# Reordered loads at the front of a hybrid decoder layer on eight cores

## The chip, the cores and the metric

One Trainium2 chip, all eight cores. Every core runs the same program on its own slice of the batch, and no core talks to another. The metric is the device time of the slowest core in microseconds (us). A matmul runs on TensorE (PE), element-wise work on VectorE (DVE), ScalarE (ACT) and GpSimd (POOL); SyncE (SP) issues most plain loads and stores and the transposes that are done by DMA, POOL issues the loads that convert float32 to bfloat16 on the way.

## The reference, cut to what matters

One layer of a decoder is applied to eight prompts of 2048 tokens and to 128 short samples of 8 tokens; a core has one prompt and 16 samples. All arrays are float32 outside, D is 1024.

```python
mod = silu(c) @ w_ada + b_ada                     # six sections: sh1, sc1, g1, sh2, sc2, g2
h = rmsnorm(x, norm_pre_mix) * (1 + sc1) + sh1
zq, zf, zi, zg, zu, zv = split(h @ w_in)          # 512 columns each
oa, s_new = hgrn2_mixer(zq, zf, zi, zg, ...)      # per token: S = diag(f) S + k v^T, o = S^T q; k = 1 - f
v = layernorm(gelu(zv), ln_g, ln_b)               # spatial gating within 128 positions
ob = gelu(zu) * (tril(w_s) @ v + b_s)
x = x + g1 * rmsnorm(concat(oa, ob) @ w_out)
h2 = rmsnorm(x) * (1 + sc2) + sh2
x = x + g2 * rmsnorm((silu(h2 @ w_gate) * (h2 @ w_up)) @ w_down)
```

Outputs are the new x of prompts and samples, the final recurrent states, and the normalised v rows of the last chunk.

## The kernel before, in words

The prompt of a core is cut into 16 tiles of 128 tokens (numbers 1 to 16), four tiles to a group (groups 1 to 4); the samples are tile 0. In the names of the norms, "0" stands for group 1, "1" for group 2, "2" for group 3.

A group's x is loaded (`load_group`), its squares are summed on ACT (`norm_squares`), its 1/rms made on POOL (`norm_rstd`), it is scaled on DVE (`scale`, L1030), transposed on PE in 32 pieces (`trc`, L651) and shifted and scaled by the conditioning on ACT (`modulate`) into hT. The matmuls with w_in are made by head for zq and zf (L492), by token tile for zi, zv, zu and zg (L461).

The order of every engine is written out by hand: PE's in `pe_order`, the others' in five programs, `pe_program`, `act_program`, `dve_program`, `pool_program` and `sp_program`. Each engine runs its program in order, and waits are on semaphores (`Ev` objects; `wait_ge(*e.by(key))` waits until an event of that key has happened). A wait holds back everything behind it on the same engine.

**The front** (up to about 117 us) is what comes ahead of the rounds: constants, the first two sections of w_ada (`ada`), group 1's norm and transposes, all heads of f and q of group 1, then zi, zv, zu of tiles 1 to 4, then group 2's transposes, then zg of tiles 1 to 4, and the first two quarters of the section g1 of w_ada (`adq`). The other four sections of w_ada come in 16 quarters, each a load of 512 KB as written and a small matmul.

**The rounds** 8 to 24 follow. A round makes f and q of one head of the next group, the four token projections of one tile, and finishes one older tile m: scores (`sc`), spatial mix (`spt`), state update (`ds`, L529), output (`o`, L541). Round 8 finishes tile 1; round 9 finishes tile 2 and projects tile 1 with w_out (`wo`). For the state update the keys of the tile are scaled on POOL (`keys`, L1466 and L1467, into kx and kf) and kf is transposed by DMA into ktok (`keys_transposed`, L1683), ahead of `ds`. The mixer's output oab is transposed by DMA into oabT (`mixed_transposed`, L1690), ahead of `wo`.

**The loads around the change.** POOL issues on one queue (q0, the one called software_dynamic): four chunks of w_ada (1 MB each as written), four half-sections of w_in for f and q (512 KB), four sections of w_in for zi, zv, zu, zg (1 MB). Quarters 0 and 1 come after the first `value_gain`, 2 and 3 after the second, the whole of w_out (2 MB as written, L1554) after the third together with keys(1), quarter 4 after the fourth. Quarters 5 and 6 come at the end of round 8. SP issues on another queue (q1, hardware_dynamic): vectors, c, x of group 1, then behind a wait for the `ada` matmuls w_spatial (tile wsraw, in mt) and the two layernorm vectors lng and lnb spread over 128 partitions, lnb after lng has landed; then, after zi of tile 1, x of group 2; then the transpose of the first keys; then, after zg of tile 1, the residual's x of tiles 1 and 2; then x of group 3.

`value_gain(1)` on POOL (L1490) and the four Bias instructions on DVE (L1259) wait for both of lng and lnb:

```python
                if i == 1:
                    e.wait_ge(*l_ln.all())
                e.tensor_tensor(out=vln(i), in0=gv[:], in1=lng[:], op=ALU.mult).then_inc(*e_vl.at(i))
```

On POOL `norm_rstd("1")` stands behind `value_gain(1)`; on DVE `scale("1")` stands behind Bias; on ACT the second `spatial_values` and the four `spatial_gate` stand behind the wait for `value_gain(1)`. In round 9 DVE multiplies the first half of w_out by a per-partition gain (L1289) once w_out has landed, and `wo` of tile 1 waits for that.

Of the kernel before, what the change touches and what calls it, by code (L numbers as in the profile page):

```python
# [11 lines left out]
D = 1024  # L12
# [163 lines left out]
def build_nc():  # L176
# [17 lines left out]
    with ExitStack() as es:  # L194
        T = lambda name, shape, dt: es.enter_context(nc.sbuf_tensor(name, shape, dt))
        Ev = lambda name, keys, step=1: Events(nc, es, name, keys, step)
# [119 lines left out]
        l_adq = [Ev("ld_adq%d" % k, [q for n, q in enumerate(QUARTERS) if n % 5 == k], 16) for k in range(5)]  # L316
        WP = [(F_, 0), (Q_, 0), (F_, 1), (Q_, 1), I_, V_, U_, G_]
        l_win = {k: Ev("ld_win%d" % n, [0], 16) for n, k in enumerate(WP)}
        l_wo = Ev("ld_wo", [0], 16)
        l_wd = [Ev("ld_wd%d" % k, (2 * k, 2 * k + 1), 16) for k in range(NJ // 2)]  # L320
        l_blk = [Ev("ld_blk%d" % k, [b for n, b in enumerate(BLOCKS) if n % NRING == k], 16) for k in range(NRING)]
        slot_of = {b: n % NRING for n, b in enumerate(BLOCKS)}
# [118 lines left out]
        def pe_program(e):  # L441
# [123 lines left out]
            def project_out(i):  # L565
                take("wo", i)
                e.wait_ge(*l_oT.by(i))
                if i == 1:
                    e.wait_ge(*e_suD.by("gw"))
                for half in range(2):  # L570
                    i_ = project(pp[3][:, half * 512:(half + 1) * 512], lambda kc: oabT[:, kc, :], lambda kc: wO[:, kc * D + half * 512:kc * D + (half + 1) * 512])
                i_.then_inc(*e_wo.at(i))
# [428 lines left out]
        def dve_program(e):  # L1001
# [274 lines left out]
            for R in ROUNDS:  # L1276
                s, r, v, gh, m, x = of_round(R)
                units = UNITS_AT.get(R, [])
                seqs = SEQ_AT.get(R, [])
                if m is not None:  # L1280
                    masked(m)
                    mixed(m)
                if r == 2 and s in NORM_OF_SLOT:
                    scale(NORM_OF_SLOT[s], range(2, 4))
                if v is not None:
                    scan(*gh)
                if R == 9:
                    e.wait_ge(*l_wo.by(0))
                    e.tensor_scalar(out=wO[:, 0:4 * D], in0=wO[:, 0:4 * D], scalar1=gnh[:, 0:1], scalar2=None, op0=ALU.mult).then_inc(*e_suD.at("gw"))  # L1289
                if R == 21:  # L1290
                    mask_keys(0)
                    product(units[0])
                    value_rows(0)
                for j in seqs[0:1]:
                    sequence(j)
                if m is not None:
                    state(m)
                if v is not None:
                    invert(*gh)
                if R >= EARLY:  # L1300
                    post_norm("m", x)
                if m is not None:
                    gated_outputs(m)
                if R == 9:
                    decay_q(*gh)
                if x is not None and R < EARLY:
                    post_norm("m", x)
                if R == 21:
                    for u, j in zip(units[1:], seqs[1:]):
                        product(u)  # L1310
                        sequence(j)
                        if u == units[2]:
                            scale(("B", 1))
                            shift(("B", 1))
                elif R > 21:
                    product(units[0])
                    for u, j in zip(units[1:], seqs[1:]):
                        sequence(j)
                        product(u)
                if R == 16:  # L1320
                    scale("S1")
                if v is not None:
                    if R != 9:
                        decay_q(*gh)
                    stats(v)
                    gate(v)
                    if r == 1 and s in NORM_OF_SLOT:
                        scale(NORM_OF_SLOT[s], range(2))
                    normed_values(v)
                    if R == 20:  # L1330
                        scale(("B", 0))
                        shift(("B", 0))
                    if R == 18:
                        sample_gain("S1")
                    for q in QUARTERS_AT.get(R, ()):
                        quarter(*q)
                if R == 19:
                    value_rows(v)
# [29 lines left out]
        def pool_program(e):  # L1368
# [15 lines left out]
            def load_quarter(n):  # L1384
                sec, k = QUARTERS[n]
                e.dma_start(out=adq_at[n], in_=w_ada[sec * 4 + k]).then_inc(*l_adq[n % 5].at((sec, k)))
# [54 lines left out]
            def decay_k(g, h):  # L1441
                e.wait_ge(*e_Pi.by((g, h)))
                e.wait_ge(*e_k.by((g, h)))
                if h == 0 and g >= 3:
                    e.wait_ge(*e_sc.by(4 * (g - 2)))
                    e.wait_ge(*e_kf.by(4 * (g - 2)))
                elif g == 2 and h == 0:
                    e.wait_ge(*e_adq.by((2, 1)))
                out = qkS[:, 512:1024] if g == 0 else kd_of(g, h, 0, 512)
                e.tensor_tensor(out=out, in0=kb_of(g, h)[:], in1=Pi[:], op=ALU.mult).then_inc(*e_kd.at((g, h)))  # L1450
# [78 lines left out]
            def load_pair(kind, p):  # L1529
                e.dma_start(out=wI_k(kind)[:, p * 2048:(p + 1) * 2048], in_=w_in[kind, :, p * 2048:(p + 1) * 2048]).then_inc(*l_win[kind, p].at(0))  # L1530

            def load_cols(k):
                e.dma_start(out=wI_k(k), in_=w_in[k]).then_inc(*l_win[k].at(0))

            load_pair(F_, 0)
            load_pair(Q_, 0)
            load_pair(F_, 1)
# [1 line left out]
            norm_rstd("0")  # L1539
            for k in (I_, V_, U_, G_):  # L1540
                load_cols(k)
            for h in range(4):
                second_half(1, h)
                decay_k(1, h)
            for i in (1, 2, 3, 4):
                if i == 2:
                    norm_rstd("1")
                value_rstd(i)
                value_gain(i)
                if i < 3:  # L1550
                    load_quarter(2 * i - 2)
                    load_quarter(2 * i - 1)
                elif i == 3:
                    e.dma_start(out=wO[:].rearrange("p (k n) -> p k n", k=4), in_=w_out.rearrange("p (k n) -> p k n", k=4)).then_inc(*l_wo.at(0))  # L1554
                else:
                    load_quarter(4)
                if i == 3:
                    keys(1)
            for R in ROUNDS:
                s, r, v, gh, m, x = of_round(R)  # L1560
                if R != 20:
                    blocks_upto(UP_FIRST.get(R, 0))
                if m is not None:
                    gated_mix(m)
                if v:
                    second_half(*gh)
                if R >= EARLY:
                    out_rstd("m", x)
                if m is not None:
                    output_rstd(m)  # L1570
                if x is not None and R < EARLY:
                    out_rstd("m", x)
                if R == 16:
                    norm_rstd("S1")
                if v is not None:
                    decay_k(*gh)
                if R < 23:
                    keys(R - 6)
                if R == 20:
                    keys(0)  # L1580
                    norm_rstd(("B", 0))
                    blocks_upto(UP_FIRST[R])
                if v is not None:
                    value_rstd(v)
                    value_gain(v)
                if x is not None:
                    residual("m", x)
                if R == 21:
                    norm_rstd(("B", 1))
                if 8 <= R <= 13:  # L1590
                    for n in range(5 + 2 * (R - 8), min(7 + 2 * (R - 8), 16)):
                        e.wait_ge(*e_adq.by(QUARTERS[n - 3]))
                        load_quarter(n)
                if R == 18:
                    sample_shift("S1")
                if r == 0 and s in NORM_OF_SLOT:
                    norm_rstd(NORM_OF_SLOT[s])
                blocks_upto(UP_LAST.get(R, 0))
# [38 lines left out]
        def sp_program(e):  # L1637
# [63 lines left out]
            e.dma_start(out=vecs_sb, in_=vecs).then_inc(*l_vecs.at(0))  # L1701
            e.dma_start(out=csb, in_=call).then_inc(*l_c.at(0))
            load_group("0")
            e.wait_ge(*e_ada.by(0))
            e.dma_start(out=wsraw, in_=wspat).then_inc(*l_ws.at(0))
            for k, (dst, row) in enumerate(((lng, R_LNG), (lnb, R_LNB))):
                if k == 1:
                    e.wait_ge(*l_ln.by(0))
                e.dma_start(out=dst[:], in_=bass.AP(vecs.tensor, row * 128, [[0, 128], [1, 512]])).then_inc(*l_ln.at(k))
            e.wait_ge(*e_zi.by(1))  # L1710
            load_group("1")
            keys_transposed(1)
            e.wait_ge(*e_zg.by(1))
            load_x("x", 1)
            load_x("x", 2)
            e.wait_ge(*e_trc.by(("1", 7)))
# [147 lines left out]
```

## Time and profile before

| | us |
|---|---|
| median of 3 runs | 958.18 (942.89 to 1054.59) |
| profiled execution, its own time | 938.99 |
| its span on the slowest core (core 3) | 937.5 |
| spans of all cores | 918.8 to 937.5 |
| PE busy | 827.1 (88%) |
| DVE busy | 421.0 (45%) |
| POOL busy | 363.9 (39%) |
| ACT busy | 298.3 (32%) |

The span is the time from the first to the last instruction of a core. Busy shares are means over the whole span; the front, which is an eighth of it, has other shares than the rest. Of the q0 and q1 queues, the page gives packets and bytes and the share of the time of the core's 16 DMA engines.

### The profile page before, as it was taken

What the parts mean: (1) busy time and instruction counts of PE and PEld (TensorE: products, weight loads), DVE (VectorE), ACT (ScalarE), POOL (GpSimd) and SP (SyncE); (2) the same over time, 40 slices, a digit from 0 to 9 for tenths busy, and PEclk for the clock granted to TensorE, in tenths of its full rate; (3) what the DMA queues carried; (4) which work ended last, traced back from release to release, by engine and by line L of the source; (5) the groups of instructions that cost most, each with busy time, mean ns of one, the idle gap of its engine ahead of it and who ended that gap; (6) DMA issues with size and microseconds to landing.
All of it is one profiled execution on the core that took longest, in us unless ns stands there. A gap on an engine that the chain in (4) does not pass through costs nothing.

```text
span 937.5 us, 15273 instructions; the slowest of 8 cores (918.8 to 937.5 us)
## 1 busy us (share of the span) xinstructions
PE 827.1 (88%) x4836; PEld 417.8 (45%) x4836; DVE 421.0 (45%) x630; ACT 298.3 (32%) x614; POOL 363.9 (39%) x456
## 2 busy tenths in 40 slices
PE   0496859896899897778999999999999999999994
PEld 0442524453454465334444444444455555554442
DVE  1175457984989976876531412133322222221111
ACT  2252444563457455433222311122111111110100
POOL 3122445764668776734230631234411111002332
PEclk9798879998999998999999999999999999999998
DMA  8999683698445338699887697646554444301322
GB/s 180 172 171 191 109 207 63 133 188 166 100 108 168 86 80 201 161 251 230 210 156 129 110 163 121 136 147 190 165 88 69 68 70 68 61 1 55 125 90 90
DMA packets 80655, 123.69 MB, mean 132 GB/s; under 512 B 44337, under 2 KB 44465, under 8 KB 79938
## 3 DMA queue, kind: packets, MB, share of 16 engines
q0 software_dynamic: 20528, 49.82, 33.7%
q1 hardware_dynamic: 60050, 72.89, 27.1%
q8 instruction: 42, 0.69, 0.3%
q14 instruction: 35, 0.29, 0.1%
HBM read 139.86 MB, written 22.81 MB: 174 GB/s over the span
## 4 chain that ended last, share of the span: by engine, by line
PE 60%; DMA 18%; DVE 10%; issue 5%; POOL 3%; ACT 2%; SPq 1%; POOLq 0%; DVEq 0%; ACTq 0%
PE pp L461 38%; PE pp L629 17%; DMA xa<-xp 5%; DMA wI<-w_in 4%; DMA ktok<-kf 3%; PE pp L492 2%; DVE Pi L1100 2%; DMA x1d<-xr 2%; DVE xa L1030 1%; DMA Gbc<-s 1%; DMA o_vp<-Pi 1%; DMA o_ss<-Gbc 1%; DVE Pb L1078 1%; DVE Sst L1146 1%; DMA tg<-s 1%
## 5 line engine op out<-in xcount | busy, mean ns | idle before, releaser
L461 PE MATMUL pp<-hT,qk 128*128 128x512 bf16 x880 | 201.8, 384 | 3.0 <-DVE Gbc L1231 1.2
L461 PEld LDWEIGHTS pp<-hT,qk 128*128 128x128 bf16 x880 | 85.8, 99 | 104.1 <-issue 10.9
L461 PE MATMUL pp<-wI,hT 128*128 128x512 bf16 x512 | 117.1, 383 | 4.7 <-DVE qk L1117 3.3
L724 ACT ACTIVATE junk<-pp 128x128 bf16<-128x128 f32 (+1 forms) x102 | 53.6, 525 | 206.7 <-PE pp L629 135.6
L1208 DVE SCALAR_TENSOR_TENSOR mt<-pp,rm,Gbc 128x1024 f32<-128x1024 f32 x34 | 42.5, 1251 | 123.6 <-POOL rm L1400 123.6
L1503 POOL TENSOR_TENSOR xr<-mt,xr 128x1024 f32<-128x1024 f32 x34 | 82.7, 2431 | 34.9 <-DVE mt L1208 32.6
L1240 DVE TENSOR_TENSOR wI<-Pi,pp 128x512 bf16<-128x512 f32 x45 | 30.9, 687 | 124.7 <-ACT Pi L880 124.7
L1240 DVE TENSOR_TENSOR wI<-Pb,pp 128x512 bf16<-128x512 f32 x43 | 29.6, 687 | 114.4 <-ACT Pb L880 114.4
L461 PEld LDWEIGHTS pp<-wI,hT 128*128 128x128 bf16 x512 | 50.2, 99 | 66.9 <-issue 10.0
L461 PE MATMUL pp<-wO,oabT 128*128 128x512 bf16 x272 | 65.6, 397 | 8.2 <-DMA oabT<-oab 6.4
L1525 POOL DMA_DIRECT2D qk<-w_gate x33 | 18.6, 564 | 136.2 <-PE pp L461 136.2
L880 ACT ACTIVATE Pi<-pp 128x512 f32<-128x512 f32 (+1 forms) x55 | 29.6, 539 | 130.2 <-PE pp L461 130.1
L1398 POOL TENSOR_SCALAR rm<-ssm 128x1 f32<-128x1 f32 x34 | 9.3, 274 | 152.0 <-ACT junk L724 151.1
L629 PE MATMUL pp<-vx,wI 128*128 128x512 bf16 x288 | 67.4, 379 | 0.0
L880 ACT ACTIVATE Pb<-pp 128x512 f32<-128x512 f32 (+1 forms) x55 | 29.0, 527 | 118.3 <-PE pp L461 118.3
L492 PE MATMUL pp<-hT,wI 128*128 128x512 bf16 x256 | 63.3, 397 | 1.0 <-DVE vx L1164 1.0
L629 PE MATMUL pp<-wO,wI 128*128 128x512 bf16 x256 | 60.5, 379 | 0.0
L1100 DVE RECIPROCAL Pi<-Pb 128x512 f32<-128x512 f32 x17 | 56.8, 3344 | 4.8 <-DMA o_vp<-Pi 4.8
L651 PE MATMUL pp<-ident,xa 128*128 128x128 f32 x160 | 28.1, 331 | 32.5 <-DVE xa L1030 24.9
L461 PEld LDWEIGHTS pp<-wO,oabT 128*128 128x128 bf16 x272 | 26.8, 101 | 40.9 <-issue 14.4
L629 PEld LDWEIGHTS pp<-vx,wI 128*128 128x128 bf16 x288 | 28.2, 98 | 34.0
L724 ACT ACTIVATE junk<-xa 128x1024 bf16<-128x1024 f32 x32 | 33.7, 1054 | 27.6 <-DMA xa<-xp 25.3
(256 smaller groups left out, 1264.1 us busy)
## 6 DMA issues: line engine op xcount, KB each, us to landing
x1d<-xr SPq DMA_DIRECT2D x17, 512.0 KB, 3.9
xr<-x1d SPq DMA_DIRECT2D x17, 512.0 KB, 3.7
qk<-w_gate POOLq DMA_DIRECT2D x33, 256.0 KB, 5.4
xa<-xp SPq DMA_DIRECT2D x16, 512.0 KB, 19.2
xr<-xp SPq DMA_DIRECT2D x16, 512.0 KB, 4.7
xa<-x1d SPq DMA_DIRECT2D x16, 512.0 KB, 5.0
yp<-xr SPq DMA_DIRECT2D x16, 512.0 KB, 2.6
qk<-w_up POOLq DMA_DIRECT2D x22, 256.0 KB, 6.6
```

Of the source, the lines that this page charges most:

```text
L461: i_ = e.matmul(out, lhsT=lhs(kc), rhs=rhs(kc), start=(kc == 0), stop=(kc == 7))
L492: i_ = e.matmul(out, lhsT=head_w(kind, h, kc), rhs=hT[:, buf_of(g), kc, :], start=(kc == 0), stop=(kc == 7))
L629: i_ = e.matmul(pr[:, half * 512:(half + 1) * 512], lhsT=act_at(j, part, c0, 128), rhs=wd_at[j][:, half * 512:(half + 1) * 512], start=(j ...
L651: i_ = e.transpose(out=out[:, t * 128:(t + 1) * 128], in_=xa[:, t, c * 128:(c + 1) * 128], identity=ident[:])
L724: e.activation(out=junk[:, 0:n], in_=src, func=AF.Square, scale=scale, accum_out=acc).then_inc(*out_ev[0].at(out_ev[1]))
L880: e.activation(out=tf[n % 2][:, 0:w], in_=bank(fills["gu", u][0][0])[:, 0:w], func=AF.Silu).then_inc(*e_si.at(u))
L1030: e.tensor_scalar(out=xa[:, t, :], in0=xa[:, t, :], scalar1=rp[:, k, t:t + 1], scalar2=None, op0=ALU.mult).then_inc(*e_xs.at((p, t)))
L1100: e.reciprocal(out=Pi[:], in_=Pb[:]).then_inc(*e_Pi.at((g, h)))
L1208: e.scalar_tensor_tensor(out=mt[:], in0=pr[:, :], scalar=rm[:, 0:1], in1=Gbc[:, smp, :], op0=ALU.mult, op1=ALU.mult).then_inc(*e_mt.at((ki ...
L1240: e.tensor_tensor(out=act_at(u[1], u[2], 0, n), in0=tf[k % 2][:, 0:n], in1=bank(fills["gu", u][0][1])[:, 0:n], op=ALU.mult).then_inc(*e_ac ...
L1503: e.tensor_tensor(out=xr[:, b, :], in0=mt[:], in1=xr[:, b, :], op=ALU.add).then_inc(*(e_x1 if kind == "m" else e_y).at(i))
L1525: e.dma_start(out=ring[k % NRING], in_=(w_gate if w == "gate" else w_up)[j]).then_inc(*l_blk[k % NRING].at((sg_, j, w)))
```

## The change

- SP: w_spatial, and now directly behind it the four loads of group 2's x, go out after the last transpose of group 1; lng and lnb follow behind them as before (lnb after lng has landed). The waits for zi and zg of tile 1 are gone.
- POOL: five quarters of w_ada are issued directly behind w_in, after a wait for the `ada` matmuls; none is left in the loop over tiles 1 to 4. keys(1) comes ahead of that loop.
- POOL: w_out is loaded in two halves in round 8, one behind the output's 1/rms of tile 1, one behind keys(2). The gain of round 9 waits for the first half, `wo` of tile 1 for the second too.

```diff
+            def load_out(half):
+                e.dma_start(out=wO[:, half * 4 * D:(half + 1) * 4 * D].rearrange("p (k n) -> p k n", k=2), in_=w_out[:, half * 4 * D:(half + 1) * 4 * D].rearrange("p (k n) -> p k n", k=2)).then_inc(*l_wo[half].at(0))
...
             for k in (I_, V_, U_, G_):
                 load_cols(k)
+            e.wait_ge(*e_ada.by(0))
+            for n in range(5):
+                load_quarter(n)
             for h in range(4):
                 second_half(1, h)
                 decay_k(1, h)
+            keys(1)
             for i in (1, 2, 3, 4):
...
                 value_rstd(i)
                 value_gain(i)
-                if i < 3:
-                    load_quarter(2 * i - 2)
-                    load_quarter(2 * i - 1)
-                elif i == 3:
-                    e.dma_start(out=wO[:].rearrange("p (k n) -> p k n", k=4), in_=w_out.rearrange("p (k n) -> p k n", k=4)).then_inc(*l_wo.at(0))
-                else:
-                    load_quarter(4)
-                if i == 3:
-                    keys(1)
...
                 if m is not None:
                     output_rstd(m)
+                if R == 8:
+                    load_out(0)
...
                 if R < 23:
                     keys(R - 6)
+                if R == 8:
+                    load_out(1)
...
             load_group("0")
-            e.wait_ge(*e_ada.by(0))
+            e.wait_ge(*e_trc.by(("0", 7)))
             e.dma_start(out=wsraw, in_=wspat).then_inc(*l_ws.at(0))
+            load_group("1")
             for k, (dst, row) in enumerate(((lng, R_LNG), (lnb, R_LNB))):
                 if k == 1:
                     e.wait_ge(*l_ln.by(0))
                 e.dma_start(out=dst[:], in_=bass.AP(vecs.tensor, row * 128, [[0, 128], [1, 512]])).then_inc(*l_ln.at(k))
-            e.wait_ge(*e_zi.by(1))
-            load_group("1")
             keys_transposed(1)
-            e.wait_ge(*e_zg.by(1))
             load_x("x", 1)
             load_x("x", 2)
```

Further, `l_wo` becomes a list of two events; DVE's gain in round 9 waits for `l_wo[0]`, and `project_out(1)` on PE additionally for `l_wo[1]`.

## Rows read from the trace of the kernel before

**Rows 1.** The page's first line: the profiled span

```profile
span 937.5 us, 15273 instructions; the slowest of 8 cores (918.8 to 937.5 us)
```

**Rows 2.** Timeline of PE, 40 to 150 us: start, duration, what, [idle before]

```profile
42.95 3.65 PE L651 MATMUL pp<-ident,xa 128*128 128x128 f32 x16 [1.43 <-ACT hT L763]
...
81.40 7.08 PE L461 MATMUL pp<-wI,hT 128*128 128x512 bf16 x32
94.43 0.45 PE L651 MATMUL pp<-ident,xa 128*128 128x128 f32 x1 [5.95 <-DVE xa L1030]
...
115.08 1.89 PE L461 MATMUL pp<-wI,hT 128*128 128x512 bf16 x8 [0.99 <-DVE vx L1164]
127.77 0.59 PE L529 MATMUL pp<-vx,ktok 128*128 128x128 bf16 x4 [10.80 <-DMA ktok<-kf]
...
128.57 3.52 PE L492 MATMUL pp<-hT,wI 128*128 128x512 bf16 x8
...
142.84 0.39 PE L529 MATMUL pp<-vx,ktok 128*128 128x128 bf16 x4
...
145.51 1.90 PE L492 MATMUL pp<-hT,wI 128*128 128x512 bf16 x8
149.24 1.02 PE L461 MATMUL pp<-wO,oabT 128*128 128x512 bf16 x4 [1.82 <-ACT Gbc L869]
```

**Rows 3.** Chain of waits, 60 to 130 us: start, duration, what

```profile
64.45 26.09 DMA xa<-xp
...
108.28 19.24 DMA ktok<-kf
```

**Rows 4.** DMA issues: tensor, queue, count, KB, median us to landing

```profile
mt<-wspat SPq DMA_DIRECT2D x1, 256.0 KB, 9.7
lng<-vecs SPq DMA_DIRECT2D x1, 256.0 KB, 17.6
lnb<-vecs SPq DMA_DIRECT2D x1, 256.0 KB, 14.1
```

**Rows 5.** Queues in 0:45, 20:45, 65:80, 223:229, 135:136 us: packets, MB, share

```profile
q0 software_dynamic: 1464, 5.61, 76.3%
...
q0 software_dynamic: 1100, 4.18, 102.5%
...
q0 software_dynamic: 241, 1.79, 81.0%
q1 hardware_dynamic: 250, 0.72, 21.1%
...
q0 software_dynamic: 227, 0.86, 88.0%
q1 hardware_dynamic: 216, 0.06, 6.7%
...
q1 hardware_dynamic: 521, 0.14, 84.3%
```

**Rows 6.** Timeline of POOL, 60 to 150 us

```profile
81.03 1.26 POOL L1490 TENSOR_TENSOR vx<-gv,lng 128x512 bf16<-128x512 f32 x1 [0.86 <-DVE gv L1177]
...
92.37 1.05 POOL L1400 TENSOR_TENSOR rp<-rp,nhalf 128x4 f32<-128x4 f32 x1
...
107.15 1.06 POOL L1467 TENSOR_TENSOR kf<-qk,PK 128x512 bf16<-128x512 bf16 x1
...
131.22 1.05 POOL L1400 TENSOR_TENSOR ro<-ro,nhalf 128x4 f32<-128x4 f32 x1
...
139.59 0.64 POOL L1386 DMA_DIRECT2D xS<-w_ada  x1
```

**Rows 7.** Timeline of SP's DMA issues, 60 to 150 us

```profile
134.08 1.52 SPq L1690 DMA_TRANSPOSE oabT<-oab  x1
136.69 1.17 SPq L1683 DMA_TRANSPOSE ktok<-kf  x1
```

**Rows 8.** Timeline of DVE, 60 to 150 us

```profile
81.07 2.08 DVE L1259 TENSOR_SCALAR Bias<-lnb,rowsum,colv 128x128 f32<-128x128 f32 x4 [0.18 <-DVE rowsum L1255]
```

More of the change, by code:

```diff
@@ L318, in build_nc @@
         l_win = {k: Ev("ld_win%d" % n, [0], 16) for n, k in enumerate(WP)}
-        l_wo = Ev("ld_wo", [0], 16)
+        l_wo = [Ev("ld_wo%d" % half, [0], 16) for half in range(2)]
         l_wd = [Ev("ld_wd%d" % k, (2 * k, 2 * k + 1), 16) for k in range(NJ // 2)]
@@ L569, in project_out @@
                     e.wait_ge(*e_suD.by("gw"))
+                    e.wait_ge(*l_wo[1].by(0))
                 for half in range(2):
@@ L1287, in dve_program @@
                 if R == 9:
-                    e.wait_ge(*l_wo.by(0))
+                    e.wait_ge(*l_wo[0].by(0))
                     e.tensor_scalar(out=wO[:, 0:4 * D], in0=wO[:, 0:4 * D], scalar1=gnh[:, 0:1], scalar2=None, op0=ALU.mult).then_inc(*e_suD.at("gw"))
```

## The prediction

> **What bounds the kernel now.** I read the page's first line for the span to work against [rows 1], then PE's timeline over the front, since PE is busy for 88% of the span and what the front can give are the holes in PE. The reader should see three there [rows 2]. PE ends zu of tiles 1 to 4 at 88.5 (81.40 + 7.08) and idles 5.95 us until group 2's first transpose at 94.43. It ends zv of tile 5 at 117.0 (115.08 + 1.89) and idles 10.80 us until the first state update at 127.77. And it waits 1.82 us ahead of w_out's first matmul at 149.24. The chain of waits names two transfers behind the large holes [rows 3]: a tile of group 2's x, issued at 64.45, takes 26.09 us, and the transpose of the first keys, issued at 108.28, takes 19.24 us. The list of DMA issues, read next, shows that small loads suffer too: 256 KB take 9.7, 17.6 and 14.1 us [rows 4].
>
> **Why they take so long.** The queues by window say it [rows 5]. From 20 to 45 us q0 alone moves 4.18 MB with its share at 102.5%: 0.167 MB per us, the DMA engines full. From 65 to 80 us, with both queues active, q0 sends 241 packets and q1 250; from 223 to 229 us, 227 and 216, although q1's are then pieces of 0.06 MB / 216, under 300 bytes, of a transpose. So the queues take turns packet by packet whatever the size, and a transpose of many small pieces crawls until q0 is empty; afterwards it runs at 521 packets per us. Each queue works in order. That is my model for what follows.
>
> The Trainium skill (DMA: Bandwidth & Descriptors, Queues, rings and completion order) agrees that each DMA engine takes turns between queues, but says it drains a whole packet of about 9 to 17 descriptors at a turn. By that rule a transpose would get by in a tenth of the turns; the equal counts above speak against it, and it is rival B.
>
> **Step 1: group 2's x goes out early.** It is issued at 46.6, when group 1's last transpose ends (42.95 + 3.65) [rows 2], instead of 62.8. Up to 45 us q0 has moved 5.61 MB [rows 5] of the 10.49 MB of its loads up to zg's section, so 4.88 MB are left. w_spatial needs some 4 us to its first packet (its 9.7 us less some 6 us for 128 packets in turns) [rows 4], so at 50.5 about 3.96 MB or 483 pieces of 8 KB are left. w_spatial's 128 packets take turns with them (7 us, to 57.5), then x's 512: 355 at 15/250 = 0.061 us a pair (to 79) and 157 beside the new quarters' 4 KB pieces at about 0.037 (0.0227 for such a piece alone, 0.014 more for one of q1): x lands at about 85, not 90.5. w_in lands no later than now, since w_spatial and lng no longer take turns with its first half-sections. So x gains only some 5 us.
>
> **Step 2: lng and lnb are late.** They stand behind x now. lng takes another 128 x 0.037 = 4.7 us (90); then lnb is issued, 4 us to its first packet and 4.7 in turns with the last quarters: 98.5. Ends: 78, if x and the two vectors ran at q1's own speed and needed no more than the times of rows 4 after it; 113, if x landed at 90.5 as now, lng 8.4 later (17.6 less the 9.2 that w_spatial ahead of it took) and lnb 14.1 after that. I take 98.5: the packet counts of rows 5 are the nearest. The value gain on POOL at 81.03 [rows 6] and Bias on DVE wait for lnb. From lnb's landing it is 1.26 for the gain, 1.42 for the norm's two small operations (the second is 92.37 + 1.05), and 1.0 to the first transpose (94.43 less 93.42): 3.9 with the gaps. Transposes start at 102.4 instead of 94.43: **+8.0**. Behind these waits on ACT stand the gelu of tile 2 and the four of zu, ready 4 us after lnb, in time.
>
> **Step 3: POOL's order.** keys(1) ahead of the loop costs the first value gain 2.1 us, hidden behind lnb. Taken out of the loop, its two operations (the second is 107.15 + 1.06 [rows 6]), w_out's issue and the quarters' give 0 to 2.1 us to the fourth tile's gain and zg's gates; I take 0.8: **-0.8**. The five quarters' issues (0.6 us each) fall at about 42 to 45, where POOL would idle. The quarters reach PE long before their use.
>
> **Step 4: the first keys.** Their transpose goes out behind lnb's issue at about 90, is in SBUF by about 103 and is wanted at 124: the 10.80 us go: **-10.8**. After such a hole eight matmuls took 3.52 us (128.57) instead of 1.90 (145.51) [rows 2]; step 5 opens another hole, so I count nothing. Group 2's and the residual's x come earlier and wait for nobody. The state update is at 124.2, 3.6 us earlier.
>
> **Step 5: w_out in round 8.** In times of before: the output's 1/rms ends at 132.27 [rows 6]; the first half goes out then, its packets at about 134.3; the second at 136.6, behind keys(2); quarters 5 and 6 at about 140.2 (139.59 now, plus 0.65 for the second issue). So q0 is busy with 3.15 MB / 0.167 = 18.9 us, until 153.2. SP issues oab's transpose at 134.08 and the second keys' at 136.69 [rows 7]; at 256 bytes these are 1024 and 512 pieces. q0 has 128 + 128 + 256 pieces in that time, so 1024 are left, 2 us more: 155.2. The second state update is wanted at 142.84 [rows 2]. PE then does what stood between it and w_out's matmul, to 147.4 (145.51 + 1.90), 4.6 us: 159.8 instead of 149.24. **+10.5**; the 1.82 us of idle time vanish in it. Ends: 0, if the transposes win, and +14, if w_out's pieces are 4 KB and slow. w_out itself lands at 141 and 148, in time for the gain and for tile 1.
>
> **Sum.** +8.0 - 0.8 - 10.8 + 10.5 = +6.9 us on the profiled execution's own 938.99 (span 937.5): 945.9. After the front PE is nearly full, so a shift there passes to the end. The median of the runs shown, 958.18, stands 19 above that execution, their lowest, 942.89, 3.9 above; for a timed run I take 945.9 + 3.9 = 950.
>
> **The rivals**, on the profiled footing:
> - A, the sum: 945.9. Chance 0.54. Its own range with lnb at 92 to 106 and +4 to +14 at step 5: 933 to 957.
> - B, transposes are not held up by q0: step 5 costs nothing and 1.6 us of slow matmuls go: 938.99 - 3.6 - 1.6 = 933.8. For it: most keys' transposes in the rounds are quick; against it: rows 5. 0.14.
> - C, lng and lnb come by 81, where Bias runs now (81.07) [rows 8]: transposes start at 88.5, -5.9 instead of +8.0; step 5 stays: 932.0. It needs q1 to win over q0 from 50 to 80, against rows 5. 0.10.
> - D, B and C together, all as the new order is written: 938.99 - 5.9 - 0.8 - 10.8 - 1.6 = 919.9, just over 2%. 0.09.
> - E, slower: the vectors at 113, the upper end of step 2. Every microsecond after 98.5 is one of PE at the transposes: +21.4, 960.4. From 110.4 on this is over 2%. For it: lnb's 14.1 us now under the same load; against it: the quarters run out about 97. 0.13.
>
> The Trainium skill (DMA: Bandwidth & Descriptors, Anatomy of one DMA) prices a load at about 2 us plus its bytes at 436 GB/s; by that lnb would take 2.6 us and the sum would be C's, but rows 4 have 14.1 us for it.
>
> **Numbers.** Within 2% is about what a measurement of this kernel can tell from no change. A, B and C lie within it, 0.78, of which I give 0.01, A's upper edge, to slower: same 0.77, faster 0.09 (D), slower 0.14 (E and that edge). The range goes on the timed footing from C's 932 to E's 960.4 with the 3.9, and a few microseconds more as the median shown stands higher still: 931 to 968; D and the worst of E are outside.
>
> **What would show it.** Step 1: x of group 2 landing at 80 to 90, w_in not later. Step 2: Bias and the value gain held until 95 to 100 by a DMA of lnb, transposes about 4 us behind. Step 4: no DMA wait at the first state update. Step 5: a wait of some 12 us at the second, by ktok, with q0 full of w_out. I am wrong if lnb lands before 85 or the second keys land within 5 us of their issue.

## The result, and the profile after

The changed kernel takes 969.18 us at the median of 4 runs (962.78 to 1045.87); the kernel before, run beside it, 950.53 (941.75 to 1054.59). The ratio is **1.0232**, with a 95% interval of 1.0178 to 1.0287: slower by 2.3%, with an interval that begins a little below 2%, where 950 us and "within 2%" had been forecast. The profiled execution took 964.09 us. (Ratios leave out executions in which a die ran slowed or that were over 1.5% above the fastest of their kernel; medians hold all.)

The first lines of the page and one of its groups, from core 2, to be read beside [rows 1]:

```profile
span 962.5 us, 15274 instructions; the slowest of 8 cores (939.5 to 962.5 us)
PE 832.9 (87%) x4836; PEld 418.4 (43%) x4836; DVE 420.2 (44%) x630; ACT 297.7 (31%) x614; POOL 363.8 (38%) x457
L461 PE MATMUL pp<-wI,hT 128*128 128x512 bf16 x512 | 120.1, 389 | 23.4 <-DVE wsT L1264 18.1
```

PE's busy time is nearly the same (832.9 us, 827.1 before); the span has grown around it. The third line is the group of input projections: of the 23.4 us that PE idled ahead of them, 18.1 were ended by `wsT`, which DVE writes behind Bias. No idle time had been forecast at that place.

To see where the loss lies, take one point on every core, the start of w_out's first matmul. Over the eight cores it stands at 146.8 us on the mean before and at 171.7 after: 25.0 us later. The mean span goes from 928.9 to 953.9 us, 25.0 longer. Behind this matmul both kernels need 782 us. So **the whole loss is made before 182 us and passed on one to one**, and the rest of the page can be put aside. PE's timeline of core 4, whose span is as long as core 2's, over this stretch (start, duration, operation, and in brackets the wait ahead of it and what ended it), to be read beside [rows 2]:

```profile
82.69 5.36 PE L461 MATMUL pp<-wI,hT 128*128 128x512 bf16 x24
108.12 3.57 PE L461 MATMUL pp<-wI,hT 128*128 128x512 bf16 x8 [20.08 <-DVE wsT L1264]
111.49 4.77 PE L652 MATMUL pp<-ident,xa 128*128 128x128 f32 x32
116.89 7.07 PE L461 MATMUL pp<-wI,hT 128*128 128x512 bf16 x32 [0.63 <-ACT hT L764]
125.14 1.89 PE L492 MATMUL pp<-hT,wI 128*128 128x512 bf16 x8 [0.39 <-DVE vx L1165]
131.03 0.39 PE L529 MATMUL pp<-vx,ktok 128*128 128x128 bf16 x4
172.95 0.58 PE L529 MATMUL pp<-vx,ktok 128*128 128x128 bf16 x4 [22.57 <-DMA ktok<-kf]
181.16 3.62 PE L461 MATMUL pp<-wO,oabT 128*128 128x512 bf16 x16
```

Two holes. The first, 20.08 us, stands ahead of zu of tile 4: its PSUM bank still holds what DVE turns into `wsT`, and `wsT` stands behind Bias on DVE. Its releaser is not its cause, as the rows of POOL and DVE say:

```profile
105.25 1.26 POOL L1491 TENSOR_TENSOR vx<-gv,lng 128x512 bf16<-128x512 f32 x1 [22.93 <-DMA lnb<-vecs]
105.22 2.16 DVE L1260 TENSOR_SCALAR Bias<-lnb,rowsum,colv 128x128 f32<-128x128 f32 x4 [22.17 <-DMA lnb<-vecs]
107.30 0.68 DVE L1264 TENSOR_TENSOR wsT<-pp,Ms 128x512 bf16<-128x512 f32 x1
108.21 2.74 DVE L1031 TENSOR_SCALAR xa<-xa,rp 128x1024 f32<-128x1024 f32 x4 [0.23 <-POOL rp L1401]
```

Both engines idle for 22 us and start together at 105.2, when lnb lands. The issue list (KB of one, then us to landing) shows the two vectors under the load that step 2 put them into, where [rows 4] have 17.6 and 14.1:

```profile
lng<-vecs SPq DMA_DIRECT2D x1, 256.0 KB, 43.6
lnb<-vecs SPq DMA_DIRECT2D x1, 256.0 KB, 10.2
```

The second hole, 22.57 us, is the second state update waiting for its transposed keys. On cores 0 to 7 that wait is 7.8, 15.6, 16.2, 9.2, 22.6, 8.8, 9.2 and 19.7 us: not one price but two, about 9 and about 18. The first state update, where the kernel before waits 8.3 to 11.4 us, waits for no DMA on any core.

### The profile page after: what moved, and what is told of

Its sections match the earlier page's. It is cut to its first block, busy times and chain, and to the rows that moved or that the text cites. A ratio compares the mean times of both kernels' runs of the same rounds, so it can differ in the third digit from the quotient of the medians.

```text
span 962.5 us, 15274 instructions; the slowest of 8 cores (939.5 to 962.5 us)
## 1 busy us (share of the span) xinstructions
PE 832.9 (87%) x4836; PEld 418.4 (43%) x4836; DVE 420.2 (44%) x630; ACT 297.7 (31%) x614; POOL 363.8 (38%) x457
## 4 chain that ended last, share of the span: by engine, by line
PE 60%; DMA 18%; DVE 10%; issue 5%; POOL 3%; ACT 1%; SPq 1%; POOLq 0%; DVEq 0%; ACTq 0%
PE pp L461 38%; PE pp L630 17%; DMA lng<-vecs 5%; DMA hT<-w_ada 4%; DMA ktok<-kf 2%; PE pp L492 2%; DVE Pi L1101 2%; DMA x1d<-xr 1%; PE pp L652 1%; DVE xa L1031 1%; DMA lnb<-vecs 1%; DMA Gbc<-s 1%; DMA hT<-xa 1%; PE pp L586 1%; DVE Sst L1147 1%
## 5 line engine op out<-in xcount | busy, mean ns | idle before, releaser
L461 PE MATMUL pp<-wI,hT 128*128 128x512 bf16 x512 | 120.1, 389 | 23.4 <-DVE wsT L1264 18.1
L1504 POOL TENSOR_TENSOR xr<-mt,xr 128x1024 f32<-128x1024 f32 x34 | 82.7, 2433 | 34.1 <-DVE mt L1209 32.3
L461 PEld LDWEIGHTS pp<-wI,hT 128*128 128x128 bf16 x512 | 50.6, 100 | 88.0 <-issue 32.6
L1241 DVE TENSOR_TENSOR wI<-Pi,pp 128x512 bf16<-128x512 f32 x45 | 30.9, 687 | 126.1 <-ACT Pi L881 126.1
L461 PE MATMUL pp<-hT,tb 128*128 128x512 bf16 x176 | 41.6, 379 | 0.5 <-DVE Gbc L1232 0.5
## 6 DMA issues: line engine op xcount, KB each, us to landing
xa<-xp SPq DMA_DIRECT2D x16, 512.0 KB, 10.1
```

The source lines that it names most:

```text
L461: i_ = e.matmul(out, lhsT=lhs(kc), rhs=rhs(kc), start=(kc == 0), stop=(kc == 7))
L1241: e.tensor_tensor(out=act_at(u[1], u[2], 0, n), in0=tf[k % 2][:, 0:n], in1=bank(fills["gu", u][0][1])[:, 0:n], op=ALU.mult).then_inc(*e_ac ...
L1504: e.tensor_tensor(out=xr[:, b, :], in0=mt[:], in1=xr[:, b, :], op=ALU.add).then_inc(*(e_x1 if kind == "m" else e_y).at(i))
```

## The experiments

Each edit is against the changed kernel, unless it says otherwise. The theory going in: **hole 1** is lnb behind x, held by the five quarters' packets on the other queue; **hole 2** is w_out in round 8, whose packets hold the DMA transposes. The ratio is to the kernel before.

**Hole 1: the vectors first.**

```
             load_group("0")
-            e.wait_ge(*e_trc.by(("0", 7)))
+            e.wait_ge(*e_ada.by(0))
             e.dma_start(out=wsraw, ...)
-            load_group("1")
             ...lng, lnb, without the wait between them
+            e.wait_ge(*e_trc.by(("0", 7)))
+            load_group("1")
```

> The changed kernel with lng and lnb issued where they were before (after the ada matmuls, each on its own semaphore, no wait between them), ahead of group 2's x; nothing else differs. Theory (the two queues take turns packet by packet, each in order; the vectors behind x hold Bias and everything behind it): lnb lands near 62, Bias runs at about 82, the hole ahead of zu goes, and group 2's transposes start 3.9 after x lands (88 to 91), at 92 to 95 instead of about 111; the first state update moves from 131 to about 115; the hole ahead of the second state update stays (8 to 23 us by core). In all some 15 us below the changed kernel, 0 to +8 us against the kernel before. Rival 1 (x itself, not the vectors, is what is late): transposes at 105 or later, within 4 us of the changed kernel. Rival 2 (the hole ahead of the second state update is a consequence of the late front): it shrinks below 5 us here and the kernel is 12 or more below the kernel before.

Ratio 1.0113 [1.0064, 1.0162], some 11 us above the kernel before where 0 to 8 had been expected. Bias runs at 83.27 on core 4 without a DMA wait. PE's first transpose of group 2 there:

```profile
99.11 0.45 PE L652 MATMUL pp<-ident,xa 128*128 128x128 f32 x1 [10.56 <-DVE xa L1031]
```

The hole has shrunk to 10.56 us, but it has not gone: x, with 256 packets more ahead of it, now lands at 95.4 (89.3 in the changed kernel), and the transposes start at 95.6 to 99.1 instead of the expected 92 to 95. The first state update comes at 117 to 122, some 11 us earlier than in the changed kernel, against 115 expected. Part of the lateness is handed from the vectors to x, which stands behind them on a queue that works in order. Hole 2 stays, at 8.5 to 22.2 us.

**Hole 1: the quarters back** in the tile loop (`if i < 3: load_quarter(2*i-2); load_quarter(2*i-1)`, and so on).

> The changed kernel with the five quarters of w_ada issued where they were before (two behind each of the first two value gains, one behind the fourth); x still ahead of the vectors, w_out still in round 8. Theory (the vectors wait both for x and for q0 to run out): with q0 empty from about 82, x lands at 82 to 84, lng at 84, lnb at 87 to 89; Bias at 88 instead of 105, transposes at 92; some 14 us below the changed kernel; the hole ahead of the second state update stays. Rival (x ahead of the vectors alone makes them late, the quarters do not matter): lnb still lands after 100 and the time is within 4 us of the changed kernel.

Ratio 1.0092 [1.0046, 1.0138].

```profile
90.34 2.15 DVE L1260 TENSOR_SCALAR Bias<-lnb,rowsum,colv 128x128 f32<-128x128 f32 x4 [7.92 <-DMA lnb<-vecs]
```

On this core, core 3, lnb lands some 15 us earlier than with the quarters ahead, in 4.6 us from its issue, and the transposes of group 2 start 14 us earlier on the mean. So the five quarters on q0 make most of lnb's lateness. Hole 2 stays here too, at 9.6 to 22.7 us.

**Hole 2: w_out's halves in the front**, behind the five quarters, and none of it in round 8.

> The changed kernel with both halves of w_out issued at the front, directly behind the five quarters, instead of in round 8; nothing else differs. Theory (w_out's pieces on q0 hold the transposes of round 8 and 9): the wait ahead of the second state update goes from 8 to 23 us by core to under 2; lnb still lands at 103 to 108, so the hole ahead of zu stays at 18 to 22 us; 10 to 20 us below the changed kernel, about 0 to +8 against the kernel before. Rival (the transposes are slow for another reason, the two quarters at the end of round 8 or their own traffic): the second state update still waits 6 us or more, and the time falls by less than 5.

Ratio 1.0071 [1.0025, 1.0117]. No core waits at the second state update, and w_out's matmul stands at 152.7 on the mean instead of 171.7. Hole 1 stays as it was (core 0), which separates the two:

```profile
105.09 2.16 DVE L1260 TENSOR_SCALAR Bias<-lnb,rowsum,colv 128x128 f32<-128x128 f32 x4 [22.50 <-DMA lnb<-vecs]
```

**Both of these edits** (vectors first, w_out in the front).

> The changed kernel with both edits: the vectors ahead of group 2's x, and w_out behind the quarters at the front. Theory: the two losses are separate and add; transposes at 92 to 95, no wait above 2 us at the first or second state update (the first keys land at 108 to 115, wanted at about 115), 925 to 930 on the profiled footing, ratio to before 0.983 to 0.993. Rival (the first keys now starve behind quarters and w_out at the front): a wait of 5 to 12 us at the first state update, no gain against the kernel before.

Ratio 0.990 [0.9818, 0.9981], as expected, though the traced execution, 939.08 us, is longer than the 925 to 930. w_out's matmul starts at 142.8 on the mean, 28.9 earlier than in the changed kernel, where the two alone gave 10.7 and 19.0 (29.7 together): the losses add, and together they are all of it.

**Hole 2 alone, on the kernel before:** w_out leaves the front and goes out in halves in round 8; nothing else is changed.

> The kernel before with w_out in two halves in round 8, as in the change, and nothing else of the change. Theory: the first keys' transpose, issued at 108, no longer stands against w_out's 2 MB but only quarters, and lands in 3 to 8 us, so the 10.8 us ahead of the first state update go or shrink below 3; a new hole of 8 to 23 us by core opens ahead of the second; the two about cancel: 0 to +10 us against the kernel before. Rival (the second hole needs the late front of the changed kernel): no wait above 4 us at the second state update and 10 or more us below the kernel before.

Ratio 1.015 [1.0106, 1.0194], beyond what was expected. The wait at the first keys, 8.3 to 11.4 us in the kernel before, is gone. The one at the second keys, which takes its place, is about as long on three cores (8.4 to 10.4 us) and longer on five (16.9 to 32.3). Core 0:

```profile
164.68 0.59 PE L529 MATMUL pp<-vx,ktok 128*128 128x128 bf16 x4 [25.19 <-DMA ktok<-kf]
```

So step 4's gain and step 5's cost are one trade, and by itself it loses.

**Which load of round 8?** The second half of w_out and the quarters behind it, held until the keys have landed (`e.wait_ge(*l_kt.by(2)); load_out(1)` at the round's end):

> The changed kernel with w_out's second half, and the two quarters behind it on POOL, issued only after the transposed keys of tile 2 have landed. Theory (the transposes wait for as much as stands on q0): only the first half's 6 us are in the way, both transposes land at about 147, wanted at 150; no wait above 2 us at the second state update, at most 3 us at w_out's first matmul; 10 to 20 us below the changed kernel, as in the run with w_out at the front. Rival (any load on q0 beside a transpose ruins it for a long time): still 8 us or more on some cores.

Ratio 1.0092 [1.0076, 1.0108]. The keys' wait falls to under 2 us, but w_out's own landing takes its place, 1.6 to 6.8 us by core where at most 3 had been expected. Core 5:

```profile
150.23 0.38 PE L529 MATMUL pp<-vx,ktok 128*128 128x128 bf16 x4 [1.79 <-DMA ktok<-kf]
161.18 5.10 PE L461 MATMUL pp<-wO,oabT 128*128 128x512 bf16 x16 [6.26 <-DMA wO<-w_out]
```

Only the quarters 5 and 6 held back:

> The changed kernel with quarters 5 and 6 issued only after the transposed keys of tile 2 have landed; both halves of w_out as in the change. Theory: q0 runs out at about 151 instead of 158 or later, the keys land at 153 to 155, the wait ahead of the second state update is 3 to 5 us on the cores that had 8 to 9, and 5 to 14 on those that had 16 to 23; 5 to 12 us below the changed kernel. Rival (w_out alone makes the hole): it stays within 3 us of what it was.

Ratio 1.0155 [1.0136, 1.0174]. Four cores wait 3.9 to 4.0 us, as turns would have it; the other four 9.7 to 20.6, where 5 to 14 had been expected. The quarters cost some 5 us on the first and don't explain the second.

**Why 18 us on some cores?** The traces first show where the two kinds part: at the transpose that goes out ahead of the keys' on the same queue, oab's. In the changed kernel it lands in 5.6 to 6.8 us on the four cores of the short wait and in 16.4 to 30.9 us on the others. The split is the same, without an exception, in the runs with the vectors first, the quarters back, the quarters late and the short pieces (below): 5.6 to 8.1 us against 16.1 to 32.7. Between 146 and 150 us, 4 us with both queues busy, the queues of core 4 and then of core 0 (packets, MB, share of 16 engines):

```profile
q1 hardware_dynamic: 36, 0.01, 29.2%
q0 software_dynamic: 6, 0.05, 8.4%
...
q0 software_dynamic: 72, 0.59, 102.3%
q1 hardware_dynamic: 64, 0.02, 3.1%
```

Core 0 takes turns, 72 packets to 64, at full speed, and its keys come 7.79 us late. On core 4 both queues nearly stand still, w_out's as well as the transpose's: 15 GB/s against 152. The packets themselves last: of those counted between 145 and 146 us, 16 of w_out's on core 2, another late one, took 713.7% of the 16 engines' time, which is some 7 us each; 22 on core 0 took 104.9%. Two guesses at the cause were tried. First, that two transposes at once do it; SP waits for oab's transpose before it issues the keys' (`if R == 8: e.wait_ge(*l_oT.by(1))`):

> The changed kernel in which SP issues the transpose of tile 2's keys only after the transpose of tile 1's mixer output has landed, so that the two are never in flight together beside q0's loads. Theory (turn-taking alone): nothing gained, all cores wait as long as q0 has work, 8 to 12 us at the second state update or a little more, and the time stays within 5 us of the changed kernel. Rival (the 16 to 23 us of some cores come from two transposes queued one behind the other beside q0's loads): every core waits 8 to 12 us, none more than 13, and the time falls by 6 to 12 us.

Ratio 1.0196 [1.0125, 1.0267], not the 6 to 12 us less that this guess asks for. (The traced execution is the longest of the four, 977.26 us; only its waits are read.) Half of the cores wait 22 us and more, with one transpose at a time, and on those oab's takes 24.6 to 32.6 us by itself; core 0:

```profile
180.02 0.58 PE L529 MATMUL pp<-vx,ktok 128*128 128x128 bf16 x4 [32.14 <-DMA ktok<-kf]
```

Second, that w_out's long pieces do it; each half goes out as two loads with pieces half as long:

> The changed kernel with each half of w_out issued as two loads of half its columns, so that q0's pieces are 4 KB instead of 8 KB; places in the program as in the change. Theory (turns are by packet): twice the turns while w_out stands on q0, so more transpose pieces get by, but q0 is busy as long as before; every core still waits 7 to 12 us at the second state update. Of the further wait of some cores: if it comes from long pieces of w_out, no core waits more than 13 us and the time is 5 to 12 us below the changed kernel; if not, some cores still wait 15 us or more and the time is within 4 us of it.

Ratio 1.0217 [1.0146, 1.0288], with waits of 7.5 to 21.7 us where the guess asked for at most 13: no difference. Both guesses fall.

**Towards a better kernel.** First, the vectors ahead, zg's section of w_in, the quarters and w_out behind x on q0:

```
-            for k in (I_, V_, U_, G_):
+            for k in (I_, V_, U_):
                 load_cols(k)
-            ...the five quarters
             ...decay_k
+            load_cols(G_)
             keys(1)
             ...
                     norm_rstd("1")
+                    for n in range(5):
+                        load_quarter(n)
+                    load_out(0)
+                    load_out(1)
```

> Vectors ahead of x, and on POOL the zg section of w_in issued behind the fourth head's keys (about 77) instead of behind zu's, the five quarters and both halves of w_out behind group 2's 1/rms (about 85). Theory (x takes turns with whatever stands on q0, so a queue without the zg section lets it through): x lands at 74 to 79 instead of 92 to 95, group 2's transposes follow zu at 88 to 90 without a hole, zg's section lands at 87, quarters by 103, w_out by 117, the first keys by 100; no DMA wait above 2 us at the first two state updates; ratio to before 0.975 to 0.985. Rival (x is bound by its own 512 packets or by memory, not by turns): x lands at 85 or later and the time is within 3 us of the run with both edits (0.990).

Ratio 0.9981 [0.9944, 1.0017]: missed. In the front x came later than the 74 to 79 expected (its last tile is read at 80.8 to 89.1 by core), but early enough for the transposes to start at 89.1 to 92.9 and the first state update at 109.8 to 115.3. But q0 was now still full when round 8's transposes went out at 117 to 123, and hole 2 came back on six cores, at 8.6 to 16.1 us; core 0:

```profile
145.99 0.59 PE L529 MATMUL pp<-vx,ktok 128*128 128x128 bf16 x4 [16.06 <-DMA ktok<-kf]
```

Then the same, with the second half of w_out held at the end of round 8 until the second keys have landed:

> The run with the late zg section, but w_out's second half goes out behind the landing of tile 2's transposed keys, ahead of quarters 5 and 6. Theory (the transposes wait for what stands on q0): 1 MB less there when the transposes of round 8 go out at 117, so q0 is empty by 113 to 117 and the keys land within 5 us; no core waits more than 3 us at the second state update, w_out's first matmul waits at most 3; the gain of the front (first state update at 110 to 115 instead of 120 to 128) is kept: ratio to before 0.978 to 0.988. Rival (a load behind the keys only moves the hole to w_out's first matmul, as the 6.3 us seen in the run with the second half late): a wait of 5 us or more there, ratio 0.988 or above.

Ratio **0.9815** [0.974, 0.989]: it beats both kernels, the one before by something near 2%. PE's timeline on core 6:

```profile
span 925.9 us, 15276 instructions; the slowest of 8 cores (909.0 to 925.9 us)
...
91.34 4.31 PE L652 MATMUL pp<-ident,xa 128*128 128x128 f32 x32
110.42 0.39 PE L529 MATMUL pp<-vx,ktok 128*128 128x128 bf16 x4
127.38 0.39 PE L529 MATMUL pp<-vx,ktok 128*128 128x128 bf16 x4
133.18 3.61 PE L461 MATMUL pp<-wO,oabT 128*128 128x512 bf16 x16 [1.23 <-DMA wO<-w_out]
```

Neither state update waits for its keys on any core. With q0 run empty, oab's transpose lands in 4.6 us on this core and the keys' in 2.5, where core 4 of the changed kernel had 30.9 for each. w_out's own landing still costs 0.7 to 3.1 us ahead of its first matmul. One step further, the fifth quarter held back too:

> As the run before it, with quarter 4 too behind w_out's second half. Theory: q0 empty by 108 to 113, no wait for the keys at all on any core; quarter 4 lands in time for the end of round 9; within 3 us of the run before it, ratio 0.977 to 0.988. Rival: quarter 4 or the second half arrive late and cost 3 us or more, ratio above 0.988.

Ratio 0.9854 [0.9764, 0.9944], not to be told from the last. No core waits for keys; w_out itself comes 2.90 us late on the slowest.

## Why the prediction missed, step by step

The places of both losses and the tiles they wait for, lnb and the second keys, were forecast, but for one waiting group of matmuls (step 2). The size of two terms was not, and they miss by nearly the same amount: on the mean of the cores the first state update comes 5.4 us later instead of 3.6 earlier (9.0 off), and from there to w_out's matmul it is 19.6 us more instead of 10.5 (9.1 off). 18 us is all that lies between the forecast +6.9 and the measured +25.

**Step 1** held as a mechanism, not in size. Group 2's x gained next to nothing by being early: on core 4 its last tile was read at 89.33, where 85 had been forecast, and on the mean of the cores at 88.3, where the kernel before has 88.6. It was issued 1.8 us later than forecast (48.38 against 46.6); where the rest of the 4 us went, the runs don't say. The queues of core 4 from 60 to 78 us (packets, MB, share):

```profile
q0 software_dynamic: 316, 2.33, 79.0%
q1 hardware_dynamic: 318, 1.17, 22.4%
```

One to one, with x's pieces half as long as q0's. By the page of the Trainium skill named in the prediction (DMA: Bandwidth & Descriptors, Queues, rings and completion order) a turn would be a packet of about 9 to 17 descriptors. The trace doesn't agree with it: the counts are 316 to 318 here, and 72 to 64 beside the transpose on core 0 in hole 2. Rival B falls with the keys of that transpose, which landed 16.8 to 30.9 us after their issue.

**Step 2** is the first failed term: +8.0 us for the transposes of group 2, 18.7 measured on the mean of the cores (111.0 against 92.3). lng was issued at 51.30 and landed 43.6 us later (94.9 instead of 90); lnb needed 10.2 instead of 8.5, landing at 105.1 instead of 98.5. The packet counts were near enough; the starts were not, because x itself ended four microseconds later, and a queue that works in order passes that to each load behind it. The second part of the miss is an overlooked consumer. The prediction let zu of group 1 go on and counted from lnb to the first transpose through the norm on POOL (3.9 us). But zu of tile 4 wanted the bank that `wsT` frees on DVE, behind Bias: its matmuls moved behind lnb too, and the transposes came 6.4 us after lnb (111.49 less 105.1). Bias had been named as waiting; what waits for DVE behind Bias had not. From the transposes to zg PE took 2.2 us less than before, which no term had.

**Step 3** fits: on the mean zg moved by 16.4 us (from 100.0 to 116.5) and the head's matmuls behind it by 15.8 (108.8 to 124.7), so some 0.6 were given back there; the forecast was 0.8. That POOL's new order did it was not tried by itself.

**Step 4** held in its mechanism: no core waits for the first keys, and the 10.80 us of [rows 2] are gone. Step 2 took them up, and more.

**Step 5** is the second failed term: +10.5 us, 19.6 measured. The model of turns (a wait of some 12 us on every core) is roughly right for four cores, 7.8 to 9.2 us, and names the right tile. On the other four the queues stall, and the wait is 15.6 to 22.6. The range of this step ended at +14 because its upper end still came from turns, only with shorter pieces; the state on core 4, in which neither queue moves, has no row in the trace of before.

**The rivals.** E forecast the right side, in part by luck: lnb came at 105 and not at 113, by which alone the time would have stayed within 2%, and what carried the kernel past it was the sum with step 5's miss. C and D fall with lnb, B and D with the second keys.

**What stays open** is why both queues stall on about half of the cores, and so why oab's transpose gets through on the others. The quarters alone don't do it (the run with only these held back), nor two transposes at once, nor the length of w_out's pieces, nor the late front (the kernel before with only this edit has it too). It needs w_out's second half: with that and the quarters held back, oab's transpose lands in 6.1 to 10.1 us on all eight cores; what the second half does to it was not tried further. It was seen only in round 8; in the front of the kernel before, where the first keys' transpose stands beside w_out, it lands after 16.8 to 19.8 us and PE waits 8.3 to 11.4, much the same on all eight cores.

## What to carry to other kernels

The two queues here shared the DMA engines packet by packet (316 to 318 from 60 to 78 us), and each works in order: moving a bulk load earlier on one queue makes loads of the other later that stand beside it, so put small awaited vectors ahead of bulk on their own queue, and ask of each wait on an engine what else stands behind it there. Have the queue of converting loads empty when DMA transposes go out: hold bulk until they have landed, as the best version does. The price is what the bulk's own reader then waits, 0.7 to 3.1 us there. (Whether a bulk load without conversion would hold the transposes as much was not tried.) Moving a load out of the way of one transpose is no gain if it lands on the next one.

## What the runs showed of the hardware

- Beside converting loads a DMA transpose has two prices in the changed kernel: PE waits 7.8 to 9.2 us for it on four cores, by turns, and 15.6 to 22.6 us on the other four of the same execution, where the bulk load's own rate falls as well (15 GB/s on core 4 against 152 on core 0, each between 146 and 150 us of its span). The longest such wait in any run was 32.3 us. Where the load's queue had run empty, the keys' transpose landed in 2.5 to 4.0 us (the best version).
- The late cores are those on which the transpose ahead in the queue is late itself: 16.4 to 30.9 us against 5.6 to 6.8.
- Both queues of a core can be slow at once: between 146 and 150 us q1's 36 packets on core 4 took 29.2% of the engines' time, where 64 on core 0 took 3.1%.
